# Two-layer hybrid decoder on eight cores: the RG-LRU recurrence spread over two periods of the tile-by-tile stage, with one ring of eight PSUM banks

## What was changed

The norm and the input products of tile t-1 stay in period t, but the input products now come after the six units. The gate products, the decays, the scan and what follows of a tile are done one period later, in period t (tile t-2). The square of a tile for its norm is taken at the end of that tile's own period, in two halves. Units, downs and recurrence take their banks from one ring of eight. The convolution's output lives in six slots instead of four, the carry of the scan is copied by GpSimd per channel block, and the tile of 80 columns gets views of its own. After the last period, the gates, decays and scan of tile 2 are still to do; in the transition the first gate rows of the heads are asked for earlier. The arithmetic is the same. Below, the parts of ScalarE and VectorE show only the new lists.

```diff
-        return ps[4 + turns[l].index(use) % 4]
+        return ps[turns[l].index(use) % 8]
...
     def bank_freed(l, *use):
 
-        k = turns[l].index(use) - 4
+        k = turns[l].index(use) - 8
         if k < 0:
             return dve.done, dve.at("x+", l, 0, 2, NTL * NKC - 1)
-        kind, t = turns[l][k][0:2]
-        if kind == "px":
-            return act.done, act.at("xes" if t == NTL - 1 else "xet", l, *turns[l][k][1:])
...
 
         pe.wait_ge(d_wrg.done, 16 * (l + 1))
         for t in range(NTL - 1):
+            b, g = t - 1, t - 2
             pe_tail_unit(l, t, 0)
-            if t > 0:
-                pe_norm((l, "mix"), t - 1)
+            if g >= 0:
+                for cc in range(4):
+                    pe_lru_gates(l, g, cc)
             pe_tail_unit(l, t, 1)
-            if t > 1:
-                pe_lru_norm(l, t - 2)
-            pe_tail_unit(l, t, 2)
-            if t > 0:
-                for cc in range(4):
-                    pe_lru_in(l, t - 1, cc)
-                pe_lru_gates(l, t - 1, 0)
-            for u in range(3, NTU):
+            if b >= 0:
+                pe_norm((l, "mix"), b)
+            for u in range(2, NTU):
                 pe_tail_unit(l, t, u)
-                if t > 0:
-                    pe_lru_gates(l, t - 1, u - 2)
             if t == NTL - 2:
                 for u in range(NTU):
                     pe_tail_unit(l, NTL - 1, u)
-            pe_tail_down(l, t)
-        pe_tail_down(l, NTL - 1)
-        pe_norm((l, "mix"), NTL - 2)
-        pe_lru_norm(l, NTL - 3)
-        pe_norm((l, "mix"), NTL - 1)
-        for cc in range(4):
-            pe_lru_in(l, NTL - 2, cc)
-        pe_lru_gates(l, NTL - 2, 0)
-        pe_lru_gates(l, NTL - 2, 1)
+            if b >= 0:
+                for cc in range(4):
+                    pe_lru_in(l, b, cc)
+            pe_tail_down(l, t, range(0, 2))
+            if g >= 0:
+                pe_lru_norm(l, g)
+            pe_tail_down(l, t, range(2, NKC))
+        q, r, e = NTL - 3, NTL - 2, NTL - 1
+        pe_tail_down(l, e, range(NKC))
+        for cc in range(4):
+            pe_lru_gates(l, q, cc)
+        pe_norm((l, "mix"), r)
+        pe_gate_rows(l, 0)
+        pe_norm((l, "mix"), e)
         pe_qk(l, 0, 0)
-        pe_lru_gates(l, NTL - 2, 2)
-        pe_lru_gates(l, NTL - 2, 3)
-        for cc in range(4):
-            pe_lru_in(l, NTL - 1, cc)
+        for cc in range(4):
+            pe_lru_in(l, r, cc)
+        pe_lru_norm(l, q)
         pe_qk(l, 0, 1)
-        pe_gate_rows(l, 0)
-        for cc in range(4):
-            pe_lru_gates(l, NTL - 1, cc)
+        for cc in range(4):
+            pe_lru_in(l, e, cc)
         pe_qk(l, 0, 2)
-        pe_lru_norm(l, NTL - 2)
+        for cc in range(4):
+            pe_lru_gates(l, r, cc)
+        for cc in range(4):
+            pe_lru_gates(l, e, cc)
         pe_qk(l, 0, 3)
-        pe_lru_norm(l, NTL - 1)
+        pe_lru_norm(l, r)
+        pe_lru_norm(l, e)
...
         elif f == "mix":
+            act.wait_ge(dve.done, dve.at("xt", l, ti, 3))
+            act.e.activation(out=xn[:, 0:4, c0:c0 + n], in_=x[:, 0:4, c0:c0 + n], func=AF.Square).then_inc(
+                act.done, act.tick())
             act.wait_ge(dve.done, dve.at("xt", l, ti, NKC - 1))
+            act.e.activation(out=xn[:, 4:8, c0:c0 + n], in_=x[:, 4:8, c0:c0 + n], func=AF.Square).then_inc(
+                act.done, act.tick("sq", key, ti))
+            return
         else:
...
     def act_tail(l):
 
         states_over(act, l)
         for t in range(NTL - 1):
+            b, g = t - 1, t - 2
+            act_tail_unit(l, t, 0)
+            if g >= 0:
+                act_lru_gates(l, g, 0)
+                act_lru_gates(l, g, 1)
+            act_tail_unit(l, t, 1)
+            if g >= 0:
+                act_lru_gates(l, g, 2)
+                act_lru_gates(l, g, 3)
+            act_tail_unit(l, t, 2)
+            if b >= 0:
+                act_root((l, "mix"), b)
+            if g >= 0:
+                act_lru_decay(l, g, 0)
+                act_lru_decay(l, g, 1)
             for u in range(3, NTU):
                 act_tail_unit(l, t, u)
             if t == NTL - 2:
                 for u in range(NTU):
                     act_tail_unit(l, NTL - 1, u)
+            for cc in range(4):
+                if g >= 0 and cc < 2:
+                    act_lru_decay(l, g, cc + 2)
+                if b >= 0:
+                    act_lru_copy(l, b, cc)
+            if b >= 0:
                 for cc in range(4):
+                    act_lru_gelu(l, b, cc)
+            if g >= 0:
+                act_lru_root(l, g)
+            act_square((l, "mix"), t)
+        q, r, e = NTL - 3, NTL - 2, NTL - 1
+        act_square((l, "mix"), e)
+        for cc in range(4):
+            act_lru_gates(l, q, cc)
+        act_root((l, "mix"), r)
+        for cc in range(2):
+            act_lru_decay(l, q, cc)
+        act_root((l, "mix"), e)
+        act_heads_first(l)
+        act_lru_decay(l, q, 2)
+        act_lru_copy(l, r, 0)
+        act_lru_decay(l, q, 3)
+        act_q(l, 0, 0)
+        act_lru_copy(l, r, 1)
+        act_lru_root(l, q)
+        for cc in range(2, 4):
+            act_lru_copy(l, r, cc)
+        for cc in range(4):
+            act_lru_gelu(l, r, cc)
+        act_q(l, 0, 1)
         act.wait_ge(d_xes.done, 16 * (l + 1))
         for cc in range(4):
+            act_lru_copy(l, e, cc)
+            act_lru_gelu(l, e, cc)
         act_q(l, 0, 2)
         for cc in range(4):
+            act_lru_gates(l, r, cc)
+        for cc in range(4):
+            act_lru_gates(l, e, cc)
+        for cc in range(4):
+            act_lru_decay(l, r, cc)
         act_q(l, 0, 3)
+        for cc in range(4):
+            act_lru_decay(l, e, cc)
+        act_lru_root(l, r)
+        act_lru_root(l, e)
...
+            b, g = t - 1, t - 2
             dve_tail_unit(l, t, 0)
+            if g >= 0:
+                dve_gated(l, g, 0)
+                dve_gated(l, g, 1)
             dve_tail_unit(l, t, 1)
+            if g >= 0:
+                dve_gated(l, g, 2)
+                dve_gated(l, g, 3)
             dve_tail_unit(l, t, 2)
+            if b >= 0:
+                for kc in range(NKC):
+                    dve_norm((l, "mix"), b, kc)
+            if g >= 0:
+                dve_scan(l, g, 0)
             dve_tail_unit(l, t, 3)
             dve_tail_unit(l, t, 4)
+            if g >= 0:
+                dve_scan(l, g, 1)
             dve_tail_unit(l, t, 5)
             if t == NTL - 2:
                 for u in range(NTU):
                     dve_tail_unit(l, NTL - 1, u)
+            if b >= 0:
+                dve_conv(l, b, 0)
+            if g >= 0:
+                dve_scan(l, g, 2)
+            if b >= 0:
+                dve_conv(l, b, 1)
+            if g >= 0:
+                dve_scan(l, g, 3)
+                dve_gate_out(l, g, 0)
+                dve_gate_out(l, g, 1)
+            elif b >= 0:
+                dve_conv(l, b, 2)
+            dve_tail_down(l, t, 0)
+            if g >= 0:
+                dve_gate_out(l, g, 2)
+                dve_gate_out(l, g, 3)
+            elif b >= 0:
+                dve_conv(l, b, 3)
+            dve_tail_down(l, t, 1)
+            dve_tail_down(l, t, 2)
+            if g >= 0:
+                for cc in range(4):
+                    dve_yl(l, g, cc)
+            dve_tail_down(l, t, 3)
+            dve_tail_down(l, t, 4)
+            if g >= 0:
+                dve_conv(l, b, 2)
+            dve_tail_down(l, t, 5)
+            dve_tail_down(l, t, 6)
+            dve_tail_down(l, t, 7)
+            if g >= 0:
+                dve_conv(l, b, 3)
         q, r, e = NTL - 3, NTL - 2, NTL - 1
         for m in range(NKC):
             dve_tail_down(l, e, m)
+        for cc in range(4):
+            dve_gated(l, q, cc)
+        for kc in range(NKC):
+            dve_norm((l, "mix"), r, kc)
+        dve_scan(l, q, 0)
         dve.wait_ge(pe.done, pe.at("downt", l, e, NKC - 1))
         dve.e.memset(R2[:], 0.0).then_inc(dve.done, dve.tick("R2z", l))
         dve.e.memset(mref[:, 0:1], 0.0).then_inc(dve.done, dve.tick())
+        dve_scan(l, q, 1)
+        for kc in range(NKC):
+            dve_norm((l, "mix"), e, kc)
+        dve_conv(l, r, 0)
+        dve_scan(l, q, 2)
+        dve_k(l, 0, 0)
+        dve_conv(l, r, 1)
+        dve_scan(l, q, 3)
+        for cc in range(4):
+            dve_gate_out(l, q, cc)
+        dve_gate_sums(l, 0)
+        for cc in range(4):
+            dve_yl(l, q, cc)
         dve_conv(l, r, 2)
+        dve_k(l, 0, 1)
         dve_conv(l, r, 3)
         for cc in range(4):
             dve_conv(l, e, cc)
+        dve_k(l, 0, 2)
+        for cc in range(4):
+            dve_gated(l, r, cc)
+        for cc in range(4):
+            dve_gated(l, e, cc)
+        dve_gate_rows(l, 0)
         for cc in range(4):
             dve_scan(l, r, cc)
+        dve_k(l, 0, 3)
         for cc in range(4):
             dve_scan(l, e, cc)
```

(157 more changed lines are left out.)

210 lines of the change are left out of this document (55 added, 155 removed).

## What the kernel has to compute

```python
def trunk(x, W, states):
    for l in range(DEPTH):                      # 2 layers, D_MODEL 1024, D_FF 2816
        x = x + 0.5 * swiglu(rmsnorm(x, g_ff1), w_ff1_gate, w_ff1_up, w_ff1_down)
        x = x + mixer(rmsnorm(x, g_mix), W, l, st)
        x = x + 0.5 * swiglu(rmsnorm(x, g_ff2), w_ff2_gate, w_ff2_up, w_ff2_down)
    return rmsnorm(x, g_final)

def mixer(u, W, l, st):                         # the RG-LRU half; 4 mLSTM heads run beside it
    z = u @ w_in                                # q, k, v, o, ig, fg, xr, yg
    ...
    xc = conv_b + sum(xp[:, j:j + T] * cw[j] for j in range(4))        # causal conv of xr
    r = sigmoid(blocks(xc) @ w_rg_a + b_rg_a)
    i = sigmoid(blocks(xc) @ w_rg_x + b_rg_x)
    log_a = -8 * r * softplus(-lru_lambda)
    a, b_in = exp(log_a), sqrt(-expm1(2 * log_a)) * (i * xc)
    h_l = scan(h = a * h + b_in)
    y_l = h_l * rsqrt(mean(h_l * h_l) + EPS) * g_lru_out * gelu(yg)
    return concat([h_m, y_l]) @ w_out
```

## The kernel as it stood

| | |
|---|---|
| median of 3 runs | 2900.31 us (2899.2 to 2901.24) |
| profiled execution, its own time | 2902.53 us |
| its span, first to last instruction | 2901.5 us |
| TensorE matmul busy | 2634.0 us (91%) |
| VectorE busy | 1368.0 us (47%) |
| ScalarE busy | 815.3 us (28%) |
| GpSimd busy | 306.1 us (11%) |
| chain that ended last, by engine | PE 81%, DVE 7%, ACT 5%, issue 4% |

### One profiled run, no edit

How to read it: one execution, slowest core, us unless ns; L and a number is a source line. 1 busy time by engine, 2 the same in 40 slices (tenths; PEclk the granted TensorE clock), 3 DMA queues, 4 the chain that set the end, 5 groups by cost and what they waited for, 6 DMA issues and landing times.

```text
span 2901.5 us, 41044 instructions; the slowest of 8 cores (2892.8 to 2901.5 us)
## 1 busy us (share of the span) xinstructions
PE 2634.0 (91%) x14608; PEld 1253.8 (43%) x14608; DVE 1368.0 (47%) x2447; ACT 815.3 (28%) x1378; POOL 306.1 (11%) x466
## 2 busy tenths in 40 slices
PE   3999998875898999999999999988759989999997
PEld 1444443332454444444444444433425444444443
DVE  1442345566567453433353244355755664453426
ACT  2401015555444211011230101255454431101013
POOL 0000001222223000000000000011232220000000
PEclk8999999897999999999999999999879989999998
DMA  9131130021101621421212132000220135131203
GB/s 182 43 66 23 37 53 1 1 44 31 24 1 30 115 52 57 82 55 34 44 23 44 22 59 37 17 1 1 44 50 1 20 60 101 44 73 52 45 1 121
DMA packets 36598, 129.76 MB, mean 45 GB/s; under 512 B 8496, under 2 KB 8880, under 8 KB 28720
## 3 DMA queue, kind: packets, MB, share of 16 engines
q0 software_dynamic: 16640, 90.86, 17.8%
q1 hardware_dynamic: 19760, 36.27, 3.9%
HBM read 199.99 MB, written 17.98 MB: 75 GB/s over the span
## 4 chain that ended last, share of the span: by engine, by line
PE 81%; DVE 7%; ACT 5%; issue 4%; DMA 2%; POOL 1%; DVEq 0%; ACTq 0%; SPq 0%; POOLq 0%
PE ps L541 19%; PE ps L546 19%; PE ps L567 19%; PE ps L909 4%; PE ps L702 3%; PE ps L730 3%; PE ps L865 2%; DVE xn L1297 2%; PE ps L870 2%; DMA x<-xT 2%; PE ps L587 2%; PE ps L483 2%; PE ps L592 2%; PE ps L609 1%; ACT xn L941 1%
## 5 line engine op out<-in xcount | busy, mean ns | idle before, releaser
L541 PE MATMUL ps<-xn,r 128*128 128x512 bf16 (+1 forms) x3040 | 614.6, 346 | 9.7 <-DVE xn L1297 7.1
L546 PE MATMUL ps<-xn,r 128*128 128x512 bf16 (+1 forms) x3040 | 610.6, 344 | 0.0
L1320 DVE TENSOR_TENSOR f_h<-f_sg,ps 128x512 bf16<-128x512 f32 (+1 forms) x380 | 226.9, 598 | 810.0 <-PE ps L546 725.1
L983 ACT ACTIVATE f_sg<-ps 128x512 f32<-128x512 f32 (+1 forms) x380 | 199.2, 525 | 1260.7 <-PE ps L541 1143.5
L567 PE MATMUL ps<-f_h,f_r 128*128 128x512 bf16 (+1 forms) x3040 | 551.1, 344 | 1.6 <-DVE x L1339 0.9
L1339 DVE SCALAR_TENSOR_TENSOR x<-ps,x 128x512 f32<-128x512 f32 (+1 forms) x560 | 328.7, 600 | 213.0 <-PE ps L567 201.9
L541 PEld LDWEIGHTS ps<-xn,r 128*128 128x128 bf16 x3040 | 262.8, 99 | 300.2 <-issue 24.2
L546 PEld LDWEIGHTS ps<-xn,r 128*128 128x128 bf16 x3040 | 265.3, 98 | 289.1 <-issue 3.8
L567 PEld LDWEIGHTS ps<-f_h,f_r 128*128 128x128 bf16 x3040 | 261.0, 98 | 289.3 <-issue 2.6
L1297 DVE SCALAR_TENSOR_TENSOR xn<-x,vec,rs 128x512 bf16<-128x512 f32 (+1 forms) x240 | 143.8, 655 | 28.1 <-ACT rs L955 28.1
L702 PE MATMUL ps<-xn,r 128*128 128x512 bf16 (+1 forms) x640 | 128.9, 356 | 15.3 <-DVE h_vw L1567 9.5
(11 more groups left out here) (198 smaller groups left out, 2315.7 us busy)
## 6 DMA issues: line engine op xcount, KB each, us to landing
r<-wgu POOLq DMA_DIRECT2D x44, 1024.0 KB, 15.4
f_r<-wdn POOLq DMA_DIRECT2D x44, 512.0 KB, 9.0
x<-xT SPq DMA_DIRECT2D x4, 2048.0 KB, 17.2
r<-win POOLq DMA_DIRECT2D x8, 1024.0 KB, 12.5
s_F<-sCT SPq DMA_DIRECT2D x16, 512.0 KB, 8.5
oCT<-s_F SPq DMA_DIRECT2D x16, 512.0 KB, 2.6
yT<-x SPq DMA_DIRECT2D x4, 2048.0 KB, 8.4
r<-wlr POOLq DMA_DIRECT2D x4, 1024.0 KB, 12.9
```

The source lines that it names most:

```text
L541: i = pe.e.matmul(pg[:, 0:n], lhsT=wt[:, kc, jj * 128:(jj + 1) * 128], rhs=xn[:, kc, c0:c0 + n], start=(kc == 0), stop=(kc == NKC - 1))
L546: i = pe.e.matmul(pu[:, 0:n], lhsT=wt[:, kc, 256 + jj * 128:256 + (jj + 1) * 128], rhs=xn[:, kc, c0:c0 + n], start=(kc == 0), stop=(kc == ...
L983: act.e.activation(out=sg[u % 2][:, 0:n], in_=ps[(b0 + 2 * u) % 7][:, 0:n], func=AF.Silu).then_inc(act.done, act.tick("sg", l, f, g, u))
L1320: dve.e.tensor_tensor(out=hg[:, jl, c0:c0 + n], in0=sg[u % 2][:, 0:n], in1=ps[(b0 + 2 * u + 1) % 7][:, 0:n], op=ALU.mult).then_inc(dve.don ...
```

## Timing with the edit

Change in run time: -1.1%.

The kernel after takes 2869.04 us (median of 4 runs, 2868.19 to 2870.29), against 2900.77 us for the kernel before beside it: a ratio of 0.9891, with a 95% interval of 0.9873 to 0.9908. That is 31.7 us less, where 64 were forecast; 2869.04 us lies within the range of 2806 to 2874, near its upper end. Times and ratios in this text are of runs that nothing disturbed.

A forecast was written before the change was run, and what follows sets the result against it. TensorE's waits on the previous tile's recurrence cost the periods; ScalarE and VectorE bound the transition. Gain of 45 - 10 - 3 = 32 us a layer, 64 over two layers: 2900 - 64 = 2836 us, range 2806 to 2874.

The forecast's parts named there:

- 64 were forecast: Whole kernel: 32 us a layer saved, 64 us over two layers, from 2900 to 2836 us.
- which waits go: Periods, TensorE: waits for the norm's square (3.37 us), a Silu (3.56) and the normalised tile (3.87) come off.
- what the lower clock cost: Three periods: clock shortfall of about 2, 5 and 6 us, beside idle time of 7.1, 12.1 and 13.1 us.
- the new waits in the periods: Periods: about 10 us taken off the gain; last convolution stands behind the last down product, next gate products need it.
- eight banks would let TensorE run ahead of the other engines: Periods: eight banks let TensorE run ahead, one of the changes to take off the waits; no size of its own.
- The wait that was foreseen: Periods: next gate products wait for the last convolution, behind the last down product; within the about 10 us for new waits.
- the transition 3 us longer: Transition, bound by ScalarE and VectorE: tile 2's gates and decays added, gate rows earlier; counted 3 us longer.
- the added work: Transition: tile 2 adds some 15 us of ScalarE and 5 us of VectorE, much of it in their idle time.
- the gate rows of the heads come earlier: Transition: its gate rows come earlier, ahead of the last scans; no separate size given.
- 45 - 10 - 3 = 32 us a layer: Per layer: some 45 us of idle and clock cost, less 10 for new waits, less 3 for the longer transition.

## Looking back

### Why the prediction was right in direction and half wrong in size

**Main cause of the result.** The kernel became 31.7 us faster (2900.8 to 2869.0 us) because TensorE no longer waits in each period for the work of the tile before: in layer 0 the three periods fell from 57.9, 67.2 and 75.1 us to 46.6, 55.5 and 69.8, 28.3 us a layer. TensorE's idle time in them fell from 32.3 to 15.0 us, and its granted clock rose from 0.97, 0.92 and 0.91 to 1.00, 0.97 and 0.95. Of the 28.3 us, 11.8 us a layer are given back in the transition to the heads, which grew from 96.5 to 108.3 us since it now has nearly the whole recurrence of tile 2 to do, of which only the end, from the last two scans on, stood there before. Both halves were tried. With the input products, and the convolutions and scans that go with them, put back behind the third unit in two of the three periods, the kernel took 2917.5 us, and TensorE waited 7.40 and 9.42 us for the normalised tile. That is more than the 3.15 and 3.87 us of the kernel before, which had two units between the norm and these products where this run had one, so the run shows the cause and not the size of the gain. With the recurrence of tile 2 left out of the transition it took 2844.9 us, and the transition 97.9 and 96.7 us in the two layers, against 96.5 and 97.0 before the change: the growth was gone.

**Right: which waits go.** The prediction named the square of the norm, a Silu behind the square roots, and the normalised tile (3.37, 3.56 and 3.87 us in the third period before). None of the three is left. It added what the lower clock cost, and in the second period it came out: 7.1 us of idle and about 2 us of clock were there, both are gone (46.60 us busy of 46.60, granted clock 1.00, the full 2.4 GHz), and most of the rest of the 11.3 us are the eight gate products that moved on to the next period (225 matmuls before, 217 after).

**Mis-sized: the new waits in the periods.** In the forecast about 10 us a layer were taken off, for gate products behind the last convolution. The third and fourth periods have 4.1 and 10.9 us idle, 15 in all, and the clock at 0.97 and 0.95 costs 5 more by its shortfall: 20 us where 10 were counted. The step that failed was that eight banks would let TensorE run ahead of the other engines. The ring of eight also ties the down products to the recurrence: the second down product takes the bank of a gelu product, and that gelu stands on ScalarE behind a copy which waits 5.46 us for VectorE; this costs 3.52 and 3.80 us. The wait that was foreseen is there at 3.39 us, but what the profile names as its end is a Silu that frees the bank. The last convolution ended at 550.48 us and its cast on GpSimd at 551.23, the gate product started at 551.61 us, so without the Silu the wait would have been 0.4 us shorter.

**Wrong: the transition 3 us longer.** That was the forecast for the stage behind the periods. It grew 11.8 us a layer, in two layers 18 us more than counted, the larger part of the miss. The step that failed was that the added work, about 15 us on ScalarE and 5 us on VectorE, would lie for the most part in their idle time, with no term at all for GpSimd. Measured, the transition has 12.7 us more work on ScalarE, 9.8 on VectorE and 10.0 on GpSimd: VectorE's share is twice what was counted, but the amounts alone do not make the growth. The idle time is there (ScalarE is busy 61.54 us of 108.3, VectorE 75.01), but each engine runs its list in order, and on all four tile 2's recurrence stands ahead of tile 3's. Its amount on one engine hardly matters. Without the decays of tile 2 on ScalarE (10.5 us less busy there) the kernel took 2865.8 us; without its norm, for which ScalarE waits 10.25 us, also 2865.8 us, and ScalarE then waited 10.31 us in that place for GpSimd; with VectorE's part of it on 8 columns in place of 512 (10.5 us less busy) 2863.1 us, and VectorE then waited 4.59 us for TensorE. That is 3.2, 3.2 and 5.9 us one at a time, where the runs of one kernel lie 1 to 2 us apart, 12.3 by sum, and 24.1 us when the whole of it is gone, GpSimd's share and the gates with it. With tile 3's norm ahead of tile 2's gates and the heads' weights asked for sooner the kernel took 2870.2 us: nothing gained, though tile 3's input products came 3.9 us sooner. What the late weights cost in the kernel without tile 2's recurrence, where TensorE waited 8.6 us for them, was not tried.

**Right: the gate rows of the heads come earlier**, as the prediction said, but no gain from it shows. Their last step (L1133) still ends the wait ahead of the first chunk, 6.5 us, as before the change: on ScalarE the steps that lead to it (from 718.74 us) wait for VectorE's last scaling of the recurrence, long after the gate rows on VectorE (at 685 us).

**The sum.** Forecast were 45 - 10 - 3 = 32 us a layer, measured 28.3 - 11.8 = 16.5: 7 us short in the periods and 9 in the transition. The periods miss 7 us and not the 10 of the waits because the eight gate products, about 2 us, also left them, and the rest, about 1 us, is within the rounding of these terms. What stays open is how the 28.3 us divide among the parts of the change. The square in halves and the ring of eight were not undone by themselves, and the run with the input products back moved scans too.

### What to carry to other kernels

When work is spread one tile further, ask where the last tile's share goes: the steady periods gain, and the stage behind them gets one tile more at its head. If that stage is a chain through several in-order lists, count the added chain as the lists order it, not the added busy time against the idle time, and expect a run that lightens one engine alone to show little. A common ring of banks gives TensorE room, but makes each user of a bank wait for whoever had it eight uses ago, so check who that is.

### What the runs showed of the hardware

Tile 3's norm on VectorE, eight operations of 128x512, took 7.41 us in the transition of the kernel after, where two GpSimd products ran beside it, and 5.39 us when it was put ahead of them. Of the sixteen operations of its line in the transition, eight of 512 columns and eight of 80, the longest shows 1759 ns; the first GpSimd product shows 1.68 us in place of its usual 1.28, the second 1.28:

```profile
L1350 DVE SCALAR_TENSOR_TENSOR xn<-x,vec,rs x16: 267/744/1759, 626.2 to 638.8; 128x512 bf16<-128x512 f32 x8, 128x80 bf16<-128x80 f32 x8
```

```profile
629.08 1.68 POOL L1973 TENSOR_TENSOR l_xc<-l_xc,l_tmp 128x512 f32<-128x512 f32 x1 [10.74 <-DVE xn L1350]
631.82 1.28 POOL L1973 TENSOR_TENSOR l_xc<-l_xc,l_tmp 128x512 f32<-128x512 f32 x1 [1.06 <-ACT l_tmp L1310]
```

The Trainium skill, in "SBUF — State Buffer", section "SBUF: two separate sides", says that a VectorE operation with two SBUF inputs and a GpSimd operation that reads SBUF share a port pair as "an exclusive lock", held for a whole instruction. By that rule each of the two stands still at times for an operation of the other, and the trace agrees in kind: 7.41 - 5.39 = 2.0 us more for the eight on VectorE, 0.4 us more for the first product on GpSimd. No run changed the GpSimd products alone.

A load of ScalarE's function table took 1.28 us wherever one stands in the kernel after. Where work was queued, it began within 0.02 us of the end of the activation ahead of it (529.04 + 0.60 and 529.66 us above), and the next activation began within 0.02 us of its own end (529.66 + 1.28 and 530.95 us). The Trainium skill, in "ScalarE: Activation LUTs", section "What ACT_TABLE_LOAD costs", gives about 1283 ns for the load, which agrees, and about 1380 ns for a drain on top, of which these rows show nothing on either side of the load: here a switch cost 1.3 us and not 2.66.
